# Cached values loaded by SyncE instead of GpSimd, and two output buffers instead of four, in the attention stage of a streaming encoder

### Which function is being tuned?

```python
def cross_attn(h, k, v, w_q, w_o):
    B, S, _ = h.shape
    q = (h @ w_q).reshape(B, S, MEM_HEADS, MEM_HEAD_DIM)
    s = jnp.einsum('bshd,bnhd->bhsn', q, k).astype(jnp.float32) * (MEM_HEAD_DIM ** -0.5)
    p = jax.nn.softmax(s, axis=-1).astype(v.dtype)
    o = jnp.einsum('bhsn,bnhd->bshd', p, v).reshape(B, S, MEM_HEADS * MEM_HEAD_DIM)
    return o @ w_o
...
    x = x + cross_attn(rmsnorm(x, g_xattn), mk, mv, w_q, w_o)
    hm = rmsnorm(x, g_mlp)
    x = x + jnp.square(jax.nn.relu(hm @ w_up)) @ w_down
```

### What does the change do?

SyncE loads the streams' values instead of GpSimd: the first four streams at step 1, right behind the load of the streams' queries, and the other four at the end of the step whose number `streams` is 0, behind a wait for the outputs of the first half. GpSimd's wait for the first scores goes. The buffers `ost` and their semaphores become two instead of four.

```diff
-        NS, OS = 4, 4
+        NS = 4
...
-        ost = sb("ost", [P, OS, PB * P])
+        ost = sb("ost", [P, 2, PB * P])
...
+                def load_values(half):
+                    if half:
+                        sp.wait_ge(o_mm, streams_of[0] + NS)
+                    for b in range(NS):
+                        sp.dma_start(sval[:, b], io["cache_mem_v"][0, NS * half + b].rearrange("(t p) h e -> p t (h e)", p=P)).then_inc(sv_in[half], 16)
+
                 for s in steps:
                     if isinstance(s.tile, int) and s.tile + 2 < STEP:
                         load_queries(s.tile + 2)
...
                         sp.dma_start(sq[:], scr["q"][STEP]).then_inc(sq_in, 16)
+                        load_values(0)
                     if s.keys is not None and s.keys[1] and s.keys[0] + 2 < STREAMS:
                         load_keys(s.keys[0] + 2)
                     for pair, m in s.outs:
                         n = pair * KD + m
                         sp.wait_ge(o_ok, out_of[pair, m] + 1)
                         sp.dma_start(scr["o"][PB * pair:PB * pair + PB, :, m].rearrange("t p n -> p t n"),
-                                     ost[:, n % OS].rearrange("p (t n) -> p t n", t=PB)).then_inc(o_st[n % OS], 16)
+                                     ost[:, n % 2].rearrange("p (t n) -> p t n", t=PB)).then_inc(o_st[n % 2], 16)
+                    if s.streams == 0:
+                        load_values(1)
...
-                def load_values(half):
-                    if half:
-                        pool.wait_ge(o_mm, streams_of[0] + NS)
-                    for b in range(NS):
-                        pool.dma_start(sval[:, b], io["cache_mem_v"][0, NS * half + b].rearrange("(t p) h e -> p t (h e)", p=P)).then_inc(sv_in[half], 16)
-
-                for stored_ in queries_stored:
-                    pool.wait_ge(*stored_)
-                pool.wait_ge(sc_mm, 1)
-                load_values(0)
-                load_values(1)
...
-                    if n >= OS:
-                        act.wait_ge(o_st[n % OS], 16 * (n // OS))
-                    nc.scalar.activation(ost[:, n % OS], o_ps[:, use % 2, 0:PB * P], ACT.Copy).then_inc(o_ok, 1)
+                    if n >= 2:
+                        act.wait_ge(o_st[n % 2], 16 * (n // 2))
+                    nc.scalar.activation(ost[:, n % 2], o_ps[:, use % 2, 0:PB * P], ACT.Copy).then_inc(o_ok, 1)
```

More of the change, by code:

```diff
@@ L1850, in _ @@
                         sp.wait_ge(klo_ok, 2)
-                        for i in range(OS):
-                            sp.wait_ge(o_st[i], 16 * KD // OS)
+                        for i in range(2):
+                            sp.wait_ge(o_st[i], 16 * KD // 2)
                         for i in range(2):
@@ L1856, in _ @@
                 sp.dma_start(scr["o"][STEP].rearrange("p m n -> p (m n)"), sot[:].rearrange("p m j b -> p (m j b)")).then_inc(ahead.o_late, 16)
-                for i in range(OS):
-                    sp.wait_ge(o_st[i], STEP // PB * KD // OS * 16)
+                for i in range(2):
+                    sp.wait_ge(o_st[i], STEP // PB * KD // 2 * 16)
             @block.gpsimd
@@ L2118, in __init__ @@
         self.w_o_in, self.source_in = [sem(f"w_o_in{k}") for k in range(KD)], [sem(f"source_in{i}") for i in range(2)]
-        self.o_st, self.o_late = [sem(f"o_st{i}") for i in range(4)], sem("o_late")
+        self.o_st, self.o_late = [sem(f"o_st{i}") for i in range(2)], sem("o_late")
         raw, first = [at(f"up_raw{e}", 8192 * e, [2, 4, 256], F32) for e in range(2)], at("up_first", 10240, [2, 2, 512], F32R)
```

### What does the profiler show before the change?

The page is one execution under the profiler, slowest core; times in us unless marked ns, Lnnn a source line. Parts: engine busy times, 40 slices in busy tenths (PEclk is TensorE's granted clock), DMA queues, the critical chain, the costliest instruction groups (busy, mean ns, idle before and its releaser), DMA issues. The chain is left out here.

```text
span 2786.6 us, 36177 instructions
## 1 busy us (share of the span) xinstructions
PE 2652.3 (95%) x14103; PEld 2328.7 (84%) x14103; DVE 1429.4 (51%) x2272; ACT 983.9 (35%) x1816; POOL 109.0 (4%) x225
## 2 busy tenths in 40 slices
PE   7998797999899999999799999999999999999998
PEld 7887565888789888788699999999978888888887
DVE  5873463432311365466676666677644444544444
ACT  4231123332322344344355546565531112211211
POOL 0003001000000001000000000000000000000001
PEclk9999899999999999999899999999999999999999
DMA  5444987354452556578853653474473333633232
GB/s 167 128 139 123 260 189 235 110 179 161 146 163 81 187 160 205 176 288 322 287 170 122 216 193 121 138 256 148 140 231 91 97 100 91 211 95 98 82 81 68
DMA packets 371572, 449.48 MB, mean 161 GB/s; under 512 B 83789, under 2 KB 311437, under 8 KB 369036
## 3 DMA queue, kind: packets, MB, share of 16 engines
q1 hardware_dynamic: 343388, 409.12, 46.3%
q0 software_dynamic: 9152, 29.40, 3.3%
q10 hardware_dynamic: 18864, 8.65, 1.1%
HBM read 295.16 MB, written 151.94 MB: 160 GB/s over the span
## 5 line engine op out<-in xcount | busy, mean ns | idle before, releaser
L2935 DVE TENSOR_TENSOR s_xs<-s_xs,s_ps_acc 128x1024 f32<-128x1024 f32 x136 | 165.9, 1221 | 388.4 <-PE s_ps_acc L83 388.4
L81 PE MATMUL banks<-s_ops,s_w 128*128 128x384 f32 (+1 forms) x960 | 314.2, 327 | 13.1 <-DVE s_part L2646 8.0
L82 PE MATMUL banks<-s_ops,s_w 128*128 128x384 f32 (+1 forms) x960 | 313.5, 327 | 0.0
L83 PE MATMUL banks<-s_ops,s_w 128*128 128x384 f32 (+1 forms) x960 | 313.4, 326 | 0.0
L81 PE MATMUL s_ps_acc<-s_w,s_a_halves 128*128 128x512 f32 x728 | 283.2, 389 | 0.0
L82 PE MATMUL s_ps_acc<-s_w,s_a_halves 128*128 128x512 f32 x728 | 283.2, 389 | 0.0
L83 PE MATMUL s_ps_acc<-s_w,s_a_halves 128*128 128x512 f32 x728 | 283.2, 389 | 0.0
L81 PEld LDWEIGHTS banks<-s_ops,s_w 128*128 128x128 f32 x960 | 180.9, 188 | 14.9 <-issue 11.5
L82 PEld LDWEIGHTS banks<-s_ops,s_w 128*128 128x128 f32 x960 | 180.9, 188 | 0.0
L83 PEld LDWEIGHTS banks<-s_ops,s_w 128*128 128x128 f32 x960 | 180.8, 188 | 0.0
L82 PEld LDWEIGHTS s_ps_acc<-s_w,s_a_halves 128*128 128x128 f32 x728 | 136.6, 188 | 28.4
(11 more groups left out here) (410 smaller groups left out, 5980.6 us busy)
## 6 DMA issues: line engine op xcount, KB each, us to landing
ahead_up_raw<-in_w_up_dram SPq DMA_DIRECT2D x96, 512.0 KB, 4.9
ahead_down_raw<-in_w_down_dram SPq DMA_DIRECT2D x64, 512.0 KB, 3.7
scr_h<-s_hs SPq DMA_DIRECT2D x16, 1792.0 KB, 7.3
scr_a<-s_c SPq DMA_DIRECT2D x32, 768.0 KB, 4.1
s_a<-scr_a SPq DMA_DIRECT2D x48, 512.0 KB, 5.0
s_x<-in_x_prompt_dram SPq DMA_DIRECT2D x32, 512.0 KB, 4.8
s_ops<-scr_h SPq DMA_DIRECT2D x20, 768.0 KB, 10.4
scr_a<-s_c SPq DMA_DIRECT2D x16, 640.0 KB, 3.3
```

Source lines behind the costliest of these rows:

```text
L81: nc.tensor.matmul(out, w_hi, x_hi, start=first, stop=False, skip_group_check=onto)
L82: nc.tensor.matmul(out, w_hi, x_lo, start=False, stop=False, skip_group_check=onto)
L83: return nc.tensor.matmul(out, w_lo, x_hi, start=False, stop=last, skip_group_check=onto)
L2935: nc.vector.tensor_tensor(xs[:, slot], xs[:, slot], acc[:, u.bank(e)].rearrange("p a n -> p (a n)"), ALU.add).then_inc(sum_ok, 1)
```

### How fast was the old version?

| | |
|---|---|
| median of 3 runs | 2793.48 us (2788.73 to 2794.25) |
| the profiled execution, its own time | 2788.73 us |
| its span in the trace | 2786.6 us |
| TensorE (PE) busy | 2652.3 us, 95% |
| VectorE (DVE) busy | 1429.4 us, 51% |
| ScalarE (ACT) busy | 983.9 us, 35% |
| GpSimd (POOL) busy | 109.0 us, 4% |
| granted TensorE clock, mean | 0.977 |
| queue q1 (hardware) | 409.12 MB, 46.3% of 16 engines' span |
| queue q0 (software) | 29.40 MB, 3.3% |

### Did it help?

New time over old: 1.0068, so slower.

The changed kernel took 2809.35 us (median of 6 runs, 2802.45 to 2813.97) against 2790.14 us of the kernel before (6 runs): ratio 1.0068, 95% interval 1.0056 to 1.0081, so 19 us or 0.7% slower. The profiled execution took 2810.39 us, its span is 2808.3 us, 21.7 us more than before, at a mean granted clock of 0.973 against 0.977.

A forecast was written before the change was run, and what follows sets the result against it. The prediction took TensorE to bound the attention stage. It added 4.5 us for the late query tile and 1 + 3 us for two output buffers: +8.5 us, 2802 us, range 2793 to 2813.

The forecast's parts named there:

- one late query tile: Attention stage: query load 12 behind SyncE's wait and 4 MB stalls ScalarE about 6.5 us; +3.5 to +6.5, say +4.5 us.
- the two buffers: Output copies wait for the store two copies back: +1 us in most steps, +3 us in the last eight outputs.
- +1 us in the steps: ScalarE's idle time hides most store waits; +1 us in all, mostly where a key load precedes the stores.
- +3 us at the end: Last eight outputs, with no scores between them: two cycles of copy and store stand against TensorE's pace, +3 us.
- two ordinary cycles: In the last eight outputs, two cycles of copy and store against TensorE's pace, reckoned at +3 us.
- most steps hide the store: In most steps ScalarE's idle time hides its wait for the store two copies back; +1 us in all.
- moving the first half of the values costs nothing: First half goes to SyncE two microseconds earlier, ahead of query and key loads that shared its DMA engines; counted as zero.

The follow-up runs named there:

- the late tile alone: Values loaded by SyncE with four output buffers, otherwise as the changed kernel, against the kernel before: 2796.15 us, ratio 1.0023.

### Why the kernel was slower, and why by more than predicted

**The main cause.** The two changes put transfers that something was about to wait for behind large loads on SyncE's in-order queue. With two output buffers, a copy by ScalarE waits for the store of two copies back, and in the steps where 1 MB of keys, or at the end 1 MB of the next stage's source, is issued just ahead of or between the stores, that wait reached 4 us. With two buffers alone the attention stage took 196.5 us instead of 184.0, and the kernel 9.8 us more. With those loads moved behind the stores the stage took 186.6 us. The other part is one query tile: it was issued behind a wait and 4 MB of values, and landed so late that ScalarE stood still for 8.25 us. With only that load put back ahead of the values, the stage of the changed kernel fell from 203.7 to 195.0 us; with that and with the key and source loads behind the stores it took 186.3 us, and the kernel 1.0011 times the time of before instead of 1.0068.

The Trainium skill, page "DMA: Bandwidth & Descriptors", section "Queues, rings and completion order", says that each DMA engine takes the descriptors of one ring in ring order, and goes round between the rings of different queues that have work. The traces agree in outcome with the first half: query tile 12 took 13.1 us to landing behind the values in SyncE's queue, and 4.8 us (four buffers) and 5.0 us (two) when it was issued ahead of them. No run here tests the second half.

**The sum.** The prediction added up to +8.5 us: 4.5 for one late query tile, 1 + 3 for the two buffers. Measured were +19 us, 2809.35 against 2790.14 us. That the time still lies inside the range of 2793 to 2813 us is owed to the width of the range, and not to the terms.

**Right: that the late query tile costs, and how.** The prediction said that the load would go out behind the wait, land 6.5 us late for ScalarE, and be absorbed in part, for +3.5 to +6.5 us. With four buffers ScalarE waited 6.76 us, TensorE 3.14 us, and the stage grew by 3.0 us, a little under that; by the timed runs the kernel grew by 6.4 us, at its upper end. The mechanism held.

**Mis-timed: the same tile beside two buffers.** The prediction had it land at 1062.5 us. In the changed kernel it landed at 1069.3 us. Of the 6.8 us, 4.9 are the later issue of the values (1053.85 instead of 1049.0 us; the whole stage began 1.6 us later, and the two buffers had held up the streams' outputs), and 1.9 are that the tile landed 15.4 us after the first of the values went out, where 13.5 had been reckoned. ScalarE waited 8.25 us and TensorE 4.63. In the stage of the profiled execution the tile cost 8.7 us, but TensorE's idle time grew by 3.3 us, about as much as beside four buffers (3.1); the other 5.3 us are the same matmuls at a lower granted clock (stage mean 0.93 against 0.97). By the timed runs it cost about 6 us beside two buffers as beside four. So it is not shown that the two losses make each other worse: in the single stages 3.0 + 12.5 = 15.5 stand against 19.6 us, in the timed runs 6.4 + 9.8 = 16.2 against 19.0 us, with intervals of about 3 us on each.

**Mis-sized, and the larger miss: the two buffers.** The prediction gave them +1 us in the steps and +3 us at the end. They cost 9.8 us alone by the timed runs, and 12.5 us of the stage. Three things were missing from that term:

- The streams' outputs in the middle. The prediction looked for steps without scores only at the end, but the outputs of the first four streams follow right behind the stores of a step that had loaded 1 MB of keys. TensorE waited 2.8 us there in the changed kernel, 4.3 us with two buffers alone.
- The source loads at the end. They are issued between the stores, and the next copy waited 4.0 us for a store behind them. The prediction named the worst landing, 6.6 us, but reckoned with two ordinary cycles.
- The clock. After both of these waits the granted clock dropped, to 0.77 and 0.52 on average over the next 6 us, and 64 matmuls took 9.5 and 10.7 us instead of 8.1 and 8.2: 3.8 us for two stalls of 6.3 us. Over the whole stage the same 1312 matmuls kept TensorE busy for 178.8 us instead of 171.5, so 7.2 of the 19.6 us are the lower clock; with two buffers alone it was 3.2 of 12.5. No term stood for it.

**Right: most steps hide the store.** In the steps before 1036 us ScalarE waited 1.4 to 2.9 us for stores several times, and the stage was at the same point to a hundredth of a microsecond. ScalarE had been idle there anyhow: up to that point it waited 8.5 us for stores and 1.0 us for a query tile, and its waits for VectorE fell by the same 9.5 us, from 39.1 to 29.6.

**Right: moving the first half of the values costs nothing,** and, with tile 12 first and four buffers, moving both halves: ratio 1.0002.

**What stays open.** By the timed runs the late tile alone costs 6.4 us (interval 4 to 9), and its stage in one profiled execution only 3.0; in that execution another 4.1 us lie behind the stage, where nothing was changed, and were not taken apart. The profiled execution of the changed kernel had a low mean clock, 0.973. Over the 39 executions of that kernel on record the clock went from 0.972 to 0.977; the ten at 0.976 or more had a median of 2806.0 us, the sixteen at 0.974 or less 2812.2 us. So a part of the 7.2 us of slower matmuls may belong to that execution and not to every one. And whether a store behind 1 MB of loads is late by its place in the queue or because the loads fill the DMA engines was not separated: moving the loads changed both.

### What carries over to other kernels?

When a load moves to another engine's queue, list what is issued behind it in that engine's program, and when each is needed. The wait it brings along delays all of those too, even where its bytes do no harm: putting one load back ahead of four took 6 us off the kernel. When a staging buffer gets fewer slots, find the step where a large load stands just ahead of the store and the consumer has no other work: the average landing time says little, and the stall can also lower the clock of what follows. Where the trace of one execution and the timed runs differ, look at the granted clock: here a stage of one profile carried several microseconds of it.

### What was unexpected of the hardware?

A wait of 3 to 4 us of TensorE was at times paid for more than once. Behind 3.2 and 4.3 us of waiting with two buffers alone, the same 64 matmuls took 9.78 us instead of 8.14, and behind 3.46 us in the changed kernel 10.67 us, where the clock was also low in the stretch before. Behind waits of 0.6 to 0.7 us they took 8.14 us in every kernel.

But the length of a wait does not settle it. With two buffers alone TensorE also waited 3.09 us, and the clock stayed full:

```profile
1119.35 0.36 PE L81 MATMUL s_ps_o<-s_pt,between_v 128*128 128x256 f32 x1 [3.09 <-ACT s_ost L1916]
1120.00:1124.00 4.00, 3.35 (x29) 3.13 (x28) 1.29 (x2) 1.16 (x4) 0.00 (x0) 1.00 0.44 131
```

So it did behind 3.06 us with the key and source loads moved behind the stores, while the same wait, 3.15 us with query tile 12 first as well and the values on SyncE, was followed by 6 us at a mean of 0.72, and one of 2.07 us in the kernel before stood in 8 us at 0.79.
